# Chunked state chain of a hybrid decoder step on eight cores: outputs computed by feature, operands of the sample chunk in other rooms, loads at other steps, and inverse-block products placed between value products

**Trace summary.** The page is one execution under the profiler, slowest core; times in us unless marked ns, Lnnn a source line. Parts: engine busy times, 40 slices in busy tenths (PEclk is TensorE's granted clock), DMA queues, the critical chain, the costliest instruction groups (busy, mean ns, idle before and its releaser), DMA issues.

```text
span 665.8 us, 18453 instructions; the slowest of 8 cores (642.2 to 665.8 us)
## 1 busy us (share of the span) xinstructions
PE 562.6 (84%) x7350; PEld 468.1 (70%) x7350; DVE 258.6 (39%) x618; ACT 244.2 (37%) x561; POOL 140.2 (21%) x246
## 2 busy tenths in 40 slices
PE   0799888989998888989678799989899897776887
PEld 0468667878777776878666799878744465765777
DVE  0542262544435373543203522534012275444432
ACT  3234436465665646365220211360017443112000
POOL 1000040000000488300148865000001000434200
PEclk9999998999999999999776678768689999899969
DMA  8999175576172444627895425135003640989640
GB/s 210 290 327 311 69 218 173 130 217 155 21 199 53 136 112 109 172 48 190 199 313 191 154 96 96 58 117 211 1 0 126 216 166 0 289 303 333 220 150 21
DMA packets 75044, 106.54 MB, mean 160 GB/s; under 512 B 57432, under 2 KB 58096, under 8 KB 66384
## 3 DMA queue, kind: packets, MB, share of 16 engines
q1 hardware_dynamic: 70816, 92.25, 45.4%
q0 software_dynamic: 2800, 10.85, 5.6%
q10 hardware_dynamic: 1344, 2.27, 1.3%
HBM read 90.25 MB, written 15.10 MB: 158 GB/s over the span
## 4 chain that ended last, share of the span: by engine, by line
PE 67%; issue 10%; DVE 7%; DMA 7%; ACT 5%; SPq 2%; DVEq 2%; ACTq 0%; POOLq 0%
PE bank L530 17%; PE bank L143 11%; PE bank L367 8%; DMA ring<-in_panels 4%; PE bank L1422 3%; PE bank L1383 3%; PE bank L1336 3%; PE bank L1406 2%; DMA hT<-in_x 2%; PE bank L1319 1%; PE bank L576 1%; PE bank L1337 1%; PE bank L246 1%; PE bank L1394 1%; PE bank L1442 1%
## 5 line engine op out<-in xcount | busy, mean ns | idle before, releaser
L530 PE MATMUL bank<-hT,ring 128*128 128x260 f32 x512 | 116.6, 385 | 4.6 <-ACT pa_sa L739 4.6
L530 PEld LDWEIGHTS bank<-hT,ring 128*128 128x128 f32 x512 | 96.2, 190 | 21.1 <-issue 6.6
L143 PE MATMUL bank<-hT,ring 128*64 128x72 f32 (+1 forms) x1376 | 58.5, 252 | 15.4 <-issue 9.2
L143 PEld LDWEIGHTS bank<-hT,ring 128*64 128x64 f32 x1376 | 54.4, 159 | 21.7 <-issue 21.0
L1071 POOL TENSOR_TENSOR prelude<-prelude,solver_tmp 128x31 f32<-128x31 f32 (+15 forms) x62 | 37.5, 604 | 9.5 <-POOL solver_tmp L1069 1.0
L1069 POOL TENSOR_TENSOR solver_tmp<-prelude 128x31 f32<-128x31 f32 (+15 forms) x62 | 34.2, 552 | 8.9
L1026 POOL DMA_DIRECT2D prelude<-rec_a x1 | 0.6, 592 | 119.0 <-DMA rec_b<-pa_kbT 119.0
L894 DVE TENSOR_TENSOR_SCAN pa_L<-pa_seg,pa_sa 128x521 f32<-128x521 f32 x8 | 10.5, 1314 | 38.0 <-ACT pa_sa L739 38.0
L1976 ACT COPY work<-bank 128x256 f32<-128x256 f32 x18 | 6.6, 372 | 46.9 <-PE bank L367 46.1
L1336 PE MATMUL bank<-work 128*128 128x128 f32 x128 | 22.8, 309 | 0.1
L2032 DVE SCALAR_TENSOR_TENSOR work<-bank,dec,work 128x64 f32<-128x64 f32 x72 | 14.9, 276 | 20.2 <-PE bank L367 17.0
(11 more groups left out here) (400 smaller groups left out, 1185.3 us busy)
## 6 DMA issues: line engine op xcount, KB each, us to landing
ring<-in_panels SPq DMA_DIRECT2D x57, 1024.0 KB, 8.0
cache<-in_panels SPq DMA_DIRECT2D x4, 1024.0 KB, 11.0
rec_z<-pa_zI SPq DMA_DIRECT2D x8, 288.0 KB, 5.9
rec_b<-pa_kbT SPq DMA_DIRECT2D x8, 288.0 KB
rec_v<-pa_akV SPq DMA_DIRECT2D x8, 288.0 KB, 5.2
rec_w<-pa_kVd SPq DMA_DIRECT2D x8, 288.0 KB, 4.8
hT<-in_panels SPq DMA_DIRECT2D x2, 1024.0 KB, 8.9
cache<-rec_z SPq DMA_DIRECT2D x7, 256.0 KB, 6.7
```

The lines of the kernel that those rows point to most:

```text
L143: last = mm(out[h], w[:, h], rhs, start=start, stop=stop)
L530: last = mm(out, w[:, k, :], hT[:, k, cols], start=(k == 0), stop=(k == KT - 1))
```

**Old kernel.**

| | before |
|---|---|
| median of three runs, us | 707.29 |
| profiled execution, its own time, us | 667.35 |
| its span on the slowest core, us | 665.8 |
| spans of the 8 cores, us | 642.2 to 665.8 |
| granted clock of the 8 cores | 0.908 to 0.941 |
| TensorE busy | 562.6 us (84%) |
| VectorE busy | 258.6 us (39%) |
| ScalarE busy | 244.2 us (37%) |
| GpSimd busy | 140.2 us (21%) |
| share of TensorE in the chain that ended last | 67% |
| share of "issue" in it | 10% |
| share of DMA in it | 7% |

**Reference program.**

```python
def step(S, inp):                      # branch B, per head, 64 x 64 state
    r_t, d_t, k_t, v_t, kk_t, a_t = inp
    Sk = jnp.einsum('bhij,bhj->bhi', S, kk_t)
    S = S * d_t[:, :, None, :] - Sk[..., None] * (kk_t * a_t)[:, :, None, :] + v_t[..., None] * k_t[:, :, None, :]
    return S, jnp.einsum('bhij,bhj->bhi', S, r_t)
...
mean = jnp.mean(o, -1, keepdims=True)
var = jnp.mean(jnp.square(o - mean), -1, keepdims=True)
o = ((o - mean) * lax.rsqrt(var + GN_EPS)) * gn_g + gn_b
o = (o + jnp.sum(r * k * r_k, -1, keepdims=True) * v) * jax.nn.silu(z)
...
m = jax.nn.sigmoid(g_a) * (o_a @ w_pa) + jax.nn.sigmoid(g_b) * (o_b @ w_pb)
y = x + gate[:, None, :] * (m @ w_out)
```

**Patch.** It has six parts. (1) The inverse-block products leave the place after the sample's scores and are cut into 8 pieces of 64 products, each ahead of one of the 8 value products; N12 pieces are copied out by VectorE instead of ScalarE, and the gate projection G_A is cut in two around the transpose of the maxima. (2) The room of the records is laid out anew: records 1 and 2, and the sample's output operands (in the room of the rotary query operand BDp and of the mask), are loaded when the prompt's scores are done; before, all of these loads began when the attention was done. (3) Step n = 1 has a zero state, so its Q product, the memset of the state, and its U are left out. (4) The outputs are computed by feature instead of by token: the operands of the product are exchanged, also where the records are made; mean and variance are products with a matrix of ones, the root is exp(-0.5 ln), and the turns with the identity go. (5) At the last step the output product comes ahead of the state's; one projection tile of the attention moves behind the variance products; loads of the later panels are put at other steps. (6) The final output is written in three parts (tiles 0-3, 4-6, 7) instead of two.

```diff
@@ attention, TensorE
-        for b in range(2):
-            ... 2 x 64 products each for G and, behind zb_tiles, for N12
-        wide(pe, nc, M, N_GA, win, bank[3:5])
+        wide_tiles(pe, nc, M, N_GA, win, bank[3:5], range(4))
         pe.wait_ge(mx_ok, 1)
         nc.tensor.transpose(bank[5][:, 0:P], mx[:, :], M.c("ident")).then_inc(mxt_mm, 1)
...
+        wide_tiles(pe, nc, M, N_GA, win, bank[3:5], range(4, KT))
...
+        def combined(n):
+            b, i = PIECES[n % 4]
...
+            for m in range(16 * i, 16 * i + 16):
+                for h in range(2):
...
+                    if n < 4:
+                        last = mm(bank[4 + n % 2][second, at], M.aO[first, PC * b + m, :], M.NG[b][first, m, :], start=True, stop=True)
+                    else:
+                        last = mm(bank[4 + n % 2][first, at], M.NG[b][second, m, :], M.N8[second, PC * b + m, HB:C], start=True, stop=True)
...
         for n in range(8):
+            combined(n)
             values(n)
@@ chain, loads
+        sp.wait_ge(M.s_mm, NP)
+        load(1)
+        load_out(1)
+        load(2)
         sp.wait_ge(M.kinv_out, 48)
         sp.wait_ge(M.o_ok, NP)
-        load_out(1)
-        for n in range(1, DEPTH):
+        for n in range(3, DEPTH):
             load(n)
         for n in range(1, CH):
             sp.wait_ge(T_ok, 2 * n)
...
+            if n == 2:
+                load_panel(sp, M, I, N_PA + 3)
+            if n == 3:
+                load_out(0)
             if n == 4:
+                load_panel(sp, M, I, N_PB)
...
+            if n == 5:
+                load_w_out(0)
+            if n == 6:
+                load_w_out(2)
+                load_panel(sp, M, I, N_PB + 1)
+            if n == 7:
+                load_w_out(1)
+            if n == 8:
+                load_panel(sp, M, I, N_PB + 2)
+                load_w_out(3)
+        load_panel(sp, M, I, N_PB + 3)
@@ chain, TensorE
-                        for h in halves:
-                            mm(four(6 + b)[h, a, :], rr[h, which, p, :], before(c)[h, p, :], start=True, stop=False)
-                        for h in halves:
-                            last = mm(four(6 + b)[h, a, :], br[h, which, p, :], X[h, p, :], start=False, stop=True)
+                    for h in halves:
+                        mm(four(6 + b)[h, a, 0:t], before(c)[h, p, :], rr[which][h, p, 0:t], start=True, stop=False)
+                    for h in halves:
+                        last = mm(four(6 + b)[h, a, 0:t], X[h, p, :], br[which][h, p, 0:t], start=False, stop=True)
...
+            if n != 1:
+                ... Q product
...
+        outputs(CH - 1, NC - 1)
+        for b in range(2):
+            pe.wait_ge(og_ok, 2 + b + 1)
+            by_heads(mm, four(X_BANK[b]), M.c("ones")[:, 0:RH], og[0][:, batch(b), :]).then_inc(mean_mm, 1)
+        states(CH - 1, NC - 1)
+        for b in range(2):
+            pe.wait_ge(csq_ok, b + 1)
+            by_heads(mm, four(6 + b), M.c("ones")[:, 0:RH], csq[0][:, batch(b), :]).then_inc(var_mm, 1)
+        wide_tiles(pe, nc, M, N_PA, M.oaT, (bank[0],), [3])
         pe.wait_ge(M.act2, 2)
-        wide_tiles(pe, nc, M, N_PA, M.oaT, (None, bank[4]), range(4, 8))
-        pe.wait_ge(T_ok, 2 * CH)
-        turned(1)
-        turned(0)
+        wide_tiles(pe, nc, M, N_PA, M.oaT, (None, bank[5]), range(4, 8))
@@ chain, ScalarE
+        def root(t, sums):
+            a.activation(t, sums, ACT.Ln, scale=1.0 / RH, bias=M.eps[:, 3:4])
+            act.drain()
+            a.activation(t, t, ACT.Exp, scale=-0.5).then_inc(rt_ok, 1)
@@ merge
+    PARTS = (slice(0, 4), slice(4, 7), slice(7, 8))
```

More of the change, by code:

```diff
@@ L1223, in attention @@
     GR = 8
-    GB, NB = ((5, 6), (7, 1)), ((3, 4), (7, 1))
+    PIECES = [(b, i) for b in range(2) for i in range(2)]
     g_mm, g_ok, n12_mm, M.n12_ok = sem("g_mm"), sem("g_ok"), sem("n12_mm"), sem("n12_ok")
@@ L1233, in _ @@
     def _(sp):
-        for n in range(N_ZA + SLOTS, N_PA + 2):
+        for n in range(N_ZA + SLOTS, N_PA + 3):
             if n == N_PA:
@@ L1349, in _ @@
         pe.wait_ge(tr_dve, 8)
-        pe.wait_ge(M.n_in, N_IN)
-        for b in range(2):
[L1353 to L1357, removed]
-        zb_tiles([4, 5, 6, 7])
[L1359 to L1369, removed]
+        zb_tiles([4, 5, 6, 7])
+        pe.wait_ge(sc_ok, GR)
+        wide_tiles(pe, nc, M, N_GA, win, bank[3:5], range(4))
         pe.wait_ge(mx_ok, 1)
@@ L1574, in _, with solved_products @@
         act.wait_ge(os_mm, 1)
+        def solved_products(n):
+            b, i = PIECES[n]
+            act.wait_ge(g_mm, n + 1)
+            for h in range(2):
+                second = slice(h * RH + HB, (h + 1) * RH)
+                last = a.copy(M.NG[b][second, 16 * i:16 * i + 16, :], bank[4 + n % 2][second, :].rearrange("p (m j) -> p m j", j=HB))
+            last.then_inc(g_ok, 1)
         for n in range(0, 8, 2):
+            if n < 4:
+                solved_products(n)
             act.wait_ge(val_mm, n + 1)
-            a.copy(vals[:, n // 2, 0:512], bank[1 + n % 4][:, :]).then_inc(val_act, 1)
+            a.copy(vals[:, n // 2, 0:512], bank[1 + n % 3][:, :]).then_inc(val_act, 1)
+            if n < 4:
+                solved_products(n + 1)
         def root(p):
@@ L1725, in value, with off_diagonal @@
             dve.wait_ge(val_mm, n + 1) if n < 7 else used(dve, M, N_UV)
-            v.tensor_copy(vals[:, n // 2, 512:D], bank[1 + n % 4][:, :]).then_inc(val_dve, 1)
-        for n in range(1, 8, 2):
-            value(n)
+            v.tensor_copy(vals[:, n // 2, 512:D], bank[1 + n % 3][:, :]).then_inc(val_dve, 1)
+        def off_diagonal(n):
+            b, i = PIECES[n - 4]
+            dve.wait_ge(n12_mm, n - 3)
+            for h in range(2):
+                first = slice(h * RH, h * RH + HB)
+                last = v.tensor_copy(M.N8[first, PC * b + 16 * i:PC * b + 16 * i + 16, HB:C], bank[4 + n % 2][first, :].rearrange("p (m t) -> p m t", t=HB))
+            last.then_inc(M.n12_ok, 1)
+        for n in range(8):
+            if n >= 4:
+                off_diagonal(n)
+            if n % 2 == 1:
+                value(n)
         for p in range(NP):
@@ L1843, in load, with load_out, load_w_out @@
             c = order[n]
-            for dst, src in ((z, M.rec_z), (b_, M.rec_b), (v_, M.rec_v), (w_, M.rec_w)):
+            for k, (dst, src) in enumerate(((z, M.rec_z), (b_, M.rec_b), (v_, M.rec_v), (w_, M.rec_w))):
+                if n == 1 and k == 0:
+                    sp.sem_inc(rec_in[n % DEPTH], 16)
+                    continue
                 sp.dma_start(dst[n % DEPTH][:, :, :], src[c]).then_inc(rec_in[n % DEPTH], 16)
+        def load_out(which):
+            for dst, src in ((rr, M.rec_r), (br, M.rec_br), (og, M.rec_o)):
+                if which == 1 and dst is og:
+                    sp.wait_ge(M.s_ok, NP)
+                sp.dma_start(dst[which], src[:, which]).then_inc(out_in[which], 16)
+        def load_w_out(n):
+            sp.dma_start(w_out[n], I["panels"][N_OUT + n]).then_inc(M.w_out_in[n], 16)
+        sp.wait_ge(M.s_mm, NP)
+        load(1)
+        load_out(1)
+        load(2)
         sp.wait_ge(M.kinv_out, 48)
         sp.wait_ge(M.o_ok, NP)
-        def load_out(which):
-            for dst, src in ((rr, M.rec_r), (br, M.rec_br), (ov, M.rec_o)):
-                sp.dma_start(dst[:, which], src[:, which]).then_inc(out_in[which], 16)
-        load_out(1)
-        for n in range(1, DEPTH):
+        for n in range(3, DEPTH):
             load(n)
@@ L1904, in _, with states, outputs @@
         mm = nc.tensor.matmul
-        pe.wait_ge(M.act2, 1)
-        pe.wait_ge(zeros, 1)
+        def states(n, c):
+            for b in range(2):
+                pe.wait_ge(X_ok, 2 * n + b + 1)
+                if n == 1:
+                    pe.wait_ge(T_ok, b + 1)
+                for a in range(4):
+                    last = by_heads(mm, four(T_BANK[b])[:, a, :], b_[n % DEPTH][:, 4 * b + a, :], X[:, 4 * b + a, :])
+                last.then_inc(t_mm, 1)
+        def outputs(n, c):
+            which, t = c - (NC - 1), (OWN, TD)[c - (NC - 1)]
+            pe.wait_ge(out_in[which], 48)
+            if which == 0:
+                pe.wait_ge(ctr_ok, 1)
+                pe.wait_ge(rt_ok, 1)
+            else:
+                pe.wait_ge(M.o_ok, NP)
+            for b in range(2):
+                pe.wait_ge(X_ok, 2 * n + b + 1)
+                for a in range(4):
+                    p = 4 * b + a
+                    for h in halves:
+                        mm(four(6 + b)[h, a, 0:t], before(c)[h, p, :], rr[which][h, p, 0:t], start=True, stop=False)
+                    for h in halves:
+                        last = mm(four(6 + b)[h, a, 0:t], X[h, p, :], br[which][h, p, 0:t], start=False, stop=True)
+                last.then_inc(o_mm, 1)
         pe.wait_ge(M.state_in, 16)
@@ L1909, in _ @@
             records(pe, n)
[L1910 to L1915, removed]
+            if n != 1:
+                for b in range(2):
```

(131 more changed lines are left out.)

174 lines of the change are left out of this document (81 added, 93 removed).

**Estimate beforehand.** TensorE was taken as the bound, with 67% of the chain of waits. Gains of 1 + 3 + 1 + 3.5 + 1 - 0.5 = 9 us against a 707 us median gave about 696; predicted 695 us, range 662 to 708.

**After the run.** The kernel now needs 5.0% less time.

| | before | after |
|---|---|---|
| median of the runs, us | 690.47 (4 runs, 672.9 to 715.65) | 640.02 (4 runs, 639.43 to 657.26) |
| ratio after / before, 95% interval | | 0.9503, 0.9476 to 0.9531 |
| profiled execution, its own time, us | 667.35 | 640.29 |
| its span on the slowest core, us | 665.8 | 638.7 |
| spans of the 8 cores, us | 642.2 to 665.8 | 626.7 to 638.7 |

The kernel after is faster by 5.0%. Of the 21 later runs of the kernel before, the only one with every core at a mean granted clock of 0.92 or more took 656.64 us, and all others, which took 669 us and more as the four here did, had cores at 0.90 or less, so that at a like clock the kernel after gained about 16.6 us (656.64 to 640.0, 2.5%) and not the 33 us of the ratio.

The account below looks back on a forecast made before the run.

Parts of the forecast that it names:

- The move of the inverse-block products: Inverse-block products, moved between the value products: the same 10.6 us come back, only part of the gaps goes; 1 us gained.
- The start of the chain: Start of the state chain: TensorE's wait for the sample's output operands shrinks, 3 us, and step 1 shortens, 1 us.
- the early loads: Chain start: output operands and records 1 and 2 load under the attention; of about 7 us, 3 us gained.
- step 1: Second step of the chain: loses its Q product and 0.43 us of VectorE behind it; 1 us gained.
- The end: Kernel end: turns and VectorE reductions go, 3.5 us; last output part, nearly 1 us; later merge panel loads cost 0.5 us.
- The rival way to the other side: End and value stretch: TensorE waits for late panel loads, small products slow the value stretch; 725 us, chance 0.08.
- The base: Whole kernel: the median of 707 us, from three earlier runs of 672.9 to 715.65 us, which the gain was set against.

**Why the prediction was wrong.**

The forecast was 695 us (662 to 708), from a gain of 9 us taken off a median of 707 us. The kernel took 640.02 us, 0.9503 of before. Two things were wrong: the gain from moving the inverse-block products, counted at 1 us, and the 707 us that the gain was taken from. (707 less 9 is 698, not the 696 of the prediction; that changes nothing.) The cores whose clock had only the two levels of full and half took 652.0 us before and 631.5 after by the median; the stretches that the change touches account for 18.5 us of it.

**The move of the inverse-block products: counted at 1 us, worth 7 to 8. This is the step of the working that failed, and the largest single cause of the gain.** The prediction said that the products are moved, not removed, and that their 10.6 us come back. They do: the stretch of the value products (from the last product with the cache values to the first keys) grew from 23.2 to 35.1 us. But the stretch that they left (from the end of the sample's scores to the first product with the cache values) shrank from 37.5 to 18.4. With the products moved alone the two stretches together took 7.4 us less than before; with them put back alone in the changed kernel they took 7.9 us more, by the medians of four and of two cores. The timeline of TensorE in the old place (core 6 of the kernel before) shows what the 10.6 us of products cost beside themselves:

```profile
408.98 2.21 PE L1356 MATMUL bank<-prelude 32*32 32x32 f32 x128
412.59 2.21 PE L1356 MATMUL bank<-prelude 32*32 32x32 f32 x128 [1.40 <-issue]
416.44 6.64 PE L143 MATMUL bank<-hT,ring 128*64 128x72 f32 x128 [1.64 <-issue]
423.01 2.17 PE L1368 MATMUL bank<-N,prelude 32*32 32x32 f32 x125
426.94 2.98 PE L1368 MATMUL bank<-N,prelude 32*32 32x32 f32 x127 [1.75 <-issue]
430.87 0.32 PE L1368 MATMUL bank<-N,prelude 32*32 32x32 f32 x4 [0.96 <-issue]
```

Gaps of 5.75 us stand between them (1.40 + 1.64 + 1.75 + 0.96). The prediction read these gaps on the slowest core alone, where TensorE waited 3.4 us between 400 and 455 us for nothing that the profile shows; on the other seven it was 4.5 to 8.1 us. On cores 0, 1 and 2 TensorE also waited 1.9, 0.6 and 5.1 us ahead of the first product for the DMA that brings the solved blocks. And the projection between the two halves (L143) takes 52 ns a product of the trace (6.64 us by 128) where the same projection after the change, on core 3, takes 32 ns:

```profile
402.69 8.10 PE L143 MATMUL bank<-hT,ring 128*64 128x72 f32 x252
```

The granted clock over that stretch was 0.77 on core 6 before and 0.90 on core 3 after: TensorE ran at half clock, 1.2 GHz, for 20.5 us of it on core 0 and for 10 us or more on every core, and after the change for 3.4 us on three cores and not at all on the other five. The Trainium skill, page "TensorE: Matmul & The Clock Gate", section "HAM oscillation — how this bites in real kernels", says that waits between groups of products drop the clock, so that the next group starts at the low rate; these two rows agree. The small products may have a part in it, which no run separates from that of the gaps: on core 6 both a gap of 1.40 us and 128 small products stood ahead of the fall to half clock at 414.7 us, and with all 512 in one run at the new place the clock stayed at half through the run without a gap. Where the products are now, the clock is low at first anyway, after the short dependent products that end the samples' attention, and that period is only a little longer (in the stretch up to the keys 6.8 to 10.2 us before and 6.8 to 13.7 after): the first value product takes 3.71 us, the later ones 1.91.

Why the gaps are gone there is shown in part. They stand at the same products of TensorE's stream on every core of one kernel, mostly 123 to 128 products apart or a multiple of it, and nothing in the program is waited for. At the new place the DMA share is 0.01, and no core has one, spread out or in one run of 512. With six needless loads of 1 MB beside that run (DMA share 0.44), a gap of 1.7 to 2.2 us came back on all eight cores, but with it only 1.9 us of the stretch. So the DMA traffic is one cause of the gaps; how the 7 to 8 us divide between gaps, the lower clock, and the wait for the solved blocks is argued from the rows above and not shown. That the gaps are fetches of instructions is not shown either, but it fits the DMA queue that the profile calls instruction: it moved 59 packets, 0.97 MB, for 7278 products, one packet to 123 products. Spreading the products between long ones is the smaller part: in one lump their stretch took 38.5 us instead of 35.1, and the kernel 637.83 us against 639.43.

**The start of the chain: counted at 4 us (3 for the early loads, 1 for step 1), measured 5.2.** From the attention's end to X of step 1 (the product with the inverse) it was 13.5 us before and 8.3 after. With the loads issued late again it took 12.8, so the loads are worth some 4.5 us (4 to 6 when the whole chain is added up in all kernels that have them): the mechanism, a DMA waited for at the chain's start, was right and its 3 us somewhat low. The 1 us for step 1 is not shown. With the loads late, the stretch took 12.8 us with the Q product left out and 12.6 with it in place.

**The end: counted at 4 us (3.5 + 1 - 0.5), with steps 5 to 8 worth 6.5.** From X of step 8 to the end it was 39.2 us before and 36.8 after, 2.4 us. Steps 5 to 8, for which nothing was forecast, lost 4.1 us. The two belong together: with the loads bunched as before, steps 5 to 8 lost 1.8 and the end 4.6 us (27.5 to 25.7, 39.2 to 34.6). So it is 6.4 or 6.5 us by either schedule, where 4 were counted; what share of them each of the turns left out, the new order and the norm's products has was not tried apart. The spreading of the loads over the chain gained nothing: the kernel with them bunched took 638.5 us.

**The rival way to the other side did not happen.** By it TensorE waits for merge panels and the small products slow the value stretch, and the time is 725 us. In the last stretch of the slowest core TensorE waits 6.3 us with nothing that the profile shows and 0.6 us for VectorE, and for no DMA; the value stretch grew by 11.9 us, 1.3 more than the products' own 10.6.

**The base, the larger part of the miss.** The forecast lies 55 us over the measured time, and the gain explains about 10 us of that. 707 us was the median of three runs, and 9 us were taken from it. A later run of that kernel took 656.64 us with all cores at 0.924 or more of the clock, so about 50 us of that median were no part of the kernel's work. The profiled execution at hand took 667.35 us, and less 9 us that gives 658 us. That about half of the measured 33 us is a lower clock in the runs before, and not the touched stretches, is what those stretches and the run of 656.64 us say; with only the products moved, two cores stood at 0.8125 of the clock from 126 us on, in code that the move does not touch. Whether the change makes such runs rarer stays open.

**What to carry to other kernels.**

The price of a block of small products is not its busy time but the stretch with and without it: gaps, and the neighbours at the lower clock. Here the better place was one where the DMA engines are quiet and TensorE's clock is low anyway; spreading the block out there saved 3.4 us of its stretch. Spreading loads moves gaps to other steps rather than removing them, and a base for a forecast is taken from an execution whose clock is known, not from the median of a few scattered runs.

**What the runs showed of the hardware.**

- TensorE has gaps at fixed places of its stream, mostly 123 to 128 products apart or a multiple of it, of 0.5 to 5 us in dense stretches under DMA traffic (share 0.3 to 0.9). There are none at a share of 0.01, and six loads of 1 MB added there brought one or two back on each core. There are none either in keys and prompt attention, where the DMA share was 0.54 on core 3 after the change but a product took 146 ns (61.24 us by 420).
- A run of 512 small products without a gap, begun at half clock, stayed at half clock to its end (mean clock of the stretch 0.72, and 0.85 with the products spread between long ones).
- Each of the two records that the trace has of a 32x32 float32 product with 32 columns took 17.3 ns at full clock (2.21 us by 128) and 27.5 ns at half (6.88 us by 250), so half the clock costs it less than double.
- The granted clock has a third level in these records, 0.8125, held by the two cores of a pair and not by the rest of their die, for up to 161 us on end (with only the products moved, cores 2 and 3 from 126 us on, and cores 0 and 1 never); there the scores took up to 36.0 us instead of 30.5.
